# Weights' steps of the paired heads placed by tile, memory of their own for the first x sums, and four more places for streamed weights

## What was changed

The steps of W_STEPS are in another order and are put behind single tiles (W_AT_TILE) and single products of the first pair (W_AT_PRODUCT). S1 and S2 lie in memory of their own, S3 and S4 in the place of two weight sums. Where two of the paired weights lay, four more places (EXTRA) hold parts of streamed weights in the last stage until the memory is needed for other things; loads are put up to five units ahead, and each unit takes the place that has been used least recently. The first three users of the ring of banks after the pairs wait for their own bank's last reader. In the last stage "state", "inter" and the steps behind them come later, the stores of the states are issued behind other weight units, and the scaling of the memory tokens is cut in four. The core of the diff:

```diff
-LEAD = 9
+AHEAD, EXTRA = 5, 4
...
 W_STEPS = (("load", "B11", 0, "R0"), ("load", "B12", 0, "R1"), ("load", "B22", 0, "R2"), ("load", "B21", 0, "R3"),
-           ("sum", "T1", 0, "Y0", "R1", "R0"), ("split", "B11", 0, "R0"), ("load", "B11", 1, "R0"), ("sum", "T2", 0, "Y1", "R2", "Y0"),
-           ("late",),
-           ("sum", "T3", 0, "Q0", "R2", "R1"), ("load", "B12", 1, "R1"), ("load", "B22", 1, "R2"),
-           ("split", "T2", 0, "Y1"), ("split", "T1", 0, "Y0"), ("split", "B21", 0, "R3"), ("sum", "T4", 0, "Y0", "Y1", "R3"), ("load", "B21", 1, "R3"),
-           ("sum", "T1", 1, "Y1", "R1", "R0"), ("split", "B11", 1, "R0"), ("sum", "T2", 1, "R0", "R2", "Y1"), ("sum", "T3", 1, "Q1", "R2", "R1"),
-           ("split", "T1", 1, "Y1"), ("sum", "T4", 1, "Y1", "R0", "R3"), ("split", "T2", 1, "R0"), ("split", "B21", 1, "R3"),
-           ("split", "T3", 0, "Q0"), ("split", "T3", 1, "Q1"),
-           ("last",), ("split", "T4", 0, "Y0"), ("split", "T4", 1, "Y1"), ("load", "B22", 0, "L0"), ("load", "B22", 1, "L1"),
-           ("split", "B22", 0, "L0"), ("split", "B22", 1, "L1"))
+           ("sum", "T1", 0, "Y0", "R1", "R0"), ("split", "B11", 0, "R0"), ("sum", "T2", 0, "Y1", "R2", "Y0"),
+           ("sum", "T3", 0, "Q0", "R2", "R1"), ("load", "B11", 1, "R0"),
+           ("split", "T2", 0, "Y1"), ("split", "T1", 0, "Y0"), ("split", "B21", 0, "R3"), ("sum", "T4", 0, "Y0", "Y1", "R3"),
+           ("load", "B12", 1, "R1"), ("load", "B22", 1, "R2"), ("sum", "T1", 1, "Y1", "R1", "R0"), ("split", "B11", 1, "R0"),
+           ("sum", "T2", 1, "R0", "R2", "Y1"), ("sum", "T3", 1, "Q1", "R2", "R1"), ("load", "B21", 1, "R3"),
+           ("split", "T1", 1, "Y1"), ("split", "T2", 1, "R0"), ("split", "B21", 1, "R3"), ("sum", "T4", 1, "Y1", "R0", "R3"),
+           ("split", "T3", 0, "Q0"), ("split", "T3", 1, "Q1"), ("load", "B22", 0, "L0"), ("load", "B22", 1, "L1"),
+           ("split", "T4", 0, "Y0"), ("split", "T4", 1, "Y1"), ("split", "B22", 0, "L0"), ("split", "B22", 1, "L1"))
+
+W_AT_TILE = (2, 2, 1, 1, 1, 0, 2, 2, 4, 2, 3, 2, 2, 0)
+W_AT_PRODUCT = (4, 1, 1, 1, 1)
+
...
-    late, last = W_STEPS.index(("late",)), W_STEPS.index(("last",))
-    early, middle, end = weights[:late], weights[late + 1:last], weights[last + 1:]
...
-        if i < 6:
-            jobs += early[len(early) * i // 6:len(early) * (i + 1) // 6]
-        else:
-            jobs += middle[len(middle) * (i - 6) // 7:len(middle) * (i - 5) // 7] if i < 13 else []
+        jobs += [weights.pop(0) for _ in range(W_AT_TILE[i])]
...
+                jobs += [("upd", 2 * PT - 1)] if j == P1 else [("keep", 1)] if j == P2 else []
+                jobs += [weights.pop(0) for _ in range(W_AT_PRODUCT[j])] if j < len(W_AT_PRODUCT) else []
             if j == P1 and q + 1 < PAIRS:
                 jobs.append(("pair_x", q + 1))
             jobs += {P1: [("upd", u - 2)], P6: [("upd", u - 1)]}.get(j, []) if q else []
...
-             ("rows", 1), ft("o", 2, 1), ("update", 1), ft("k", 2, 0), ft("k", 2, 1), ft("v", 2, 0), ("state", 2), ft("v", 2, 1), ft("z", 2, 0),
-             ("turn", 2), ft("z", 2, 1), ("scores", 2), ft("zx", 3), ft("qx", 0), ("inter", 2), ft("q", 3, 0), ("intra", 2), ft("q", 3, 1), ("den", 2),
...
+             ("turn", 2), ft("z", 2, 1), ("scores", 2), ft("zx", 3), ("state", 2), ft("qx", 0), ft("qx", 1), ("inter", 2), ft("q", 3, 0), ("intra", 2),
+             ft("q", 3, 1), ("den", 2), ft("qx", 2), ("back", 2), ("gated", 2), ("square", 2), ft("o", 3, 0), ft("o", 3, 1), ("norm", 2), ft("k", 3, 0),
...
+    places, held, use = [], {}, {}
+    ends = [jobs.index(("mem_split",))] * 2 + [jobs.index(("y_split", 0))] * 2
+    for s, (j, name) in enumerate(stream):
+        if s < STREAM_0 + STREAM:
+            p = s % STREAM
+        elif name[0] == "mv":
+            p = min((0, 1), key=lambda p: max(held.get(p, -1), held.get(p + 1, -1))) if name[1] % 2 == 0 else places[-1][0] + 1
+        else:
+            free = list(range(STREAM)) + [STREAM + n for n in range(EXTRA) if j < ends[n] and name[0] != "w_out"]
+            p = min(free, key=lambda p: (held.get(p, -1), p))
+        places.append((p, held.get(p)))
+        held[p] = s
...
-            at = max(stream[s - STREAM + 1][0], j - LEAD)
+            before = places[s][1]
+            at = max(stream[max(s - AHEAD, 0)][0], first_own if before is None else stream[before + 1][0])
         prep[at].append(("w", name, s))
...
-    sst = place("sst", [P, 4, 4, P])
-    assert at[0] <= end
+    s34 = place("s34", [P, 2, 4, P])
+    assert at[0] <= at_q_end
...
+    extra = place("extra", [P, EXTRA, 2, KD, P], F32R)
...
+    s2 = place("s2", [P, 4, P])
+    rewind(end)
+    sums_of = {"S1": s1[:, :, :], "S2": s2[:, :, :], "S3": s34[:, 0], "S4": s34[:, 1]}
...
-            if job[:2] == ("ft", "k") and job[2] >= 2 and job[3] == 0:
+            if job in (("ft", "v", 2, 1), ("ft", "z", 3, 0)):
                 h = job[2] - 1
                 store(C_own_out[h], Cf[:, :, :], "C_updated", 4 * h + 2, "C_stored")
                 store(C_smp_out[h], c0[:, :, :], "C_updated", 4 * h + 4, "c0_stored")
-            if job[:2] == ("ft", "v") and job[2] >= 1 and job[3] == 1:
-
-                h = job[2] - 1
+            if job in (("ft", "v", 1, 1), ("ft", "z", 2, 1), ("ft", "z", 3, 1)):
+
+                h = 0 if job[1] == "v" else job[2] - 1
                 sp.wait_ge(S["c0_stored"], 16 * (h + 1))
                 sp.wait_ge(S["products"], PRODUCTS)
                 sp.dma_start(c0[:, :, :], C_start[h + 1]).then_inc(S["c0_loaded"], 16)
...
-            s1, s2, s3, s4 = (sst[:, n] for n in range(4))
-            if q == 0:
-
-                pool.wait_ge(S["wt_low"], wt_split("T3", 1))
             pool.wait_ge(S["x_scaled"], steady(p + 1))
+            s1, s2, s3, s4 = (sums_of[f"S{n}"] for n in range(1, 5))
...
+                elif name == "S3":
+
+                    pool.wait_ge(S["wt_low"], wt_split("T3", 0))
                 if name in ("S2", "S4"):
...
-            if group_of("ft", "k", 1, 0) <= g < group_of("ft", "k", 1, 0) + RING:
-                pe.wait_ge(S["v1_made"], PAIRS)
+            if group_of("ft", "k", 1, 0) <= g < group_of("ft", "k", 1, 0) + RING - 1:
+
+                pe.wait_ge(S[{0: "k2_made", 1: "u3_made", 2: "v1_made", 3: "u3_made"}[g % RING]], PAIRS)
             wait(pe, freed(g), g // RING)
...
-                        act.wait_ge(*stream_used(item[2] - STREAM))
+                        before = PLACE_OF[item[1]][1]
+                        if before is None:
+                            act.wait_ge(S["products"], PRODUCTS)
+                        else:
+                            act.wait_ge(*stream_used(before))
...
             elif j == P7:
+                if q == 0:
+
+                    dve.wait_ge(S["wt_low"], wt_split("T4", 1))
                 dve.tensor_tensor(u3s[:, :], p1s[:, :], odd, ALU.add).then_inc(S["u3_made"], 1)
```

More of the change, by code:

```diff
@@ L126, in plan @@
         jobs += after.get(n, [])
-    last_of_head_0 = len(jobs) - 1
     steps = {0: ["den"], 1: ["back", "gated"], 2: ["square"], 3: ["norm"], 4: ["root"], 5: ["rows"], 6: ["update"]}
     weights = [(("wt",) + (n,)) for n in range(len(W_STEPS))]
-    late, last = W_STEPS.index(("late",)), W_STEPS.index(("last",))
-    early, middle, end = weights[:late], weights[late + 1:last], weights[last + 1:]
+    assert sum(W_AT_TILE) + sum(W_AT_PRODUCT) == len(W_STEPS)
     for i in range(PT):
@@ L146, in plan @@
             u = 2 * PT + 4 * q
-            if q == 0 and j == P1:
-                jobs += [("upd", 2 * PT - 1)] + end + [("keep", 1)]
+            if q == 0:
+                jobs += [("upd", 2 * PT - 1)] if j == P1 else [("keep", 1)] if j == P2 else []
+                jobs += [weights.pop(0) for _ in range(W_AT_PRODUCT[j])] if j < len(W_AT_PRODUCT) else []
             if j == P1 and q + 1 < PAIRS:
@@ L153, in plan @@
     u = 2 * PT + 4 * PAIRS
-    jobs += [ft("k", 1, 0), ("upd", u - 2), ft("k", 1, 1), ("upd", u - 1), ft("v", 1, 0), ("state", 1), ft("v", 1, 1), ft("q", 1, 0), ("turn", 1),
-             ft("q", 1, 1), ft("o", 1, 0), ("scores", 1), ft("o", 1, 1), ft("z", 1, 0), ("inter", 1), ft("z", 1, 1), ("intra", 1), ft("zx", 0), ("den", 1),
-             ft("zx", 1), ("back", 1), ("gated", 1), ft("zx", 2), ("square", 1), ft("q", 2, 0), ("norm", 1), ft("q", 2, 1), ("root", 1), ft("o", 2, 0),
-             ("rows", 1), ft("o", 2, 1), ("update", 1), ft("k", 2, 0), ft("k", 2, 1), ft("v", 2, 0), ("state", 2), ft("v", 2, 1), ft("z", 2, 0),
-             ("turn", 2), ft("z", 2, 1), ("scores", 2), ft("zx", 3), ft("qx", 0), ("inter", 2), ft("q", 3, 0), ("intra", 2), ft("q", 3, 1), ("den", 2),
-             ft("qx", 1), ("back", 2), ("gated", 2), ft("qx", 2), ("square", 2), ft("o", 3, 0), ("norm", 2), ft("o", 3, 1), ("root", 2),
-             ("update", 2), ("rows", 2)]
@@ L161, in plan @@
-    h = H - 1
[L162 to L166, removed]
```

(58 more changed lines are left out.)

## What the kernel has to compute

```python
def hybrid_layer(x, mem_k, mem_v, C0, n0, m0, conv0, g_norm, w_in, b_if, g_head, conv_w, conv_b, w_out):
    xn = rms_norm(x, g_norm)
    proj = xn @ w_in                                    # (T, 1024) @ (1024, 8200)
    (q, k, v, o_pre, z_ml, i_pre, f_pre, b_g, c_g, xc, z_cv, q_x, z_x) = split_in(proj)
    h, C, n, m = mlstm_chunkwise(heads(q), heads(k) * HD ** -0.5, heads(v), i_pre, logf, C0, n0, m0)
    h = rms_norm(jax.nn.sigmoid(heads(o_pre)) * h, g_head)
    y_ml = h.reshape(B, T, ML_WIDTH) * jax.nn.silu(z_ml)
    y_cv = b_g * conv3(c_g * xc) * jax.nn.silu(z_cv)
    y_xa = softmax_attention(q_x, mem_k, mem_v) * jax.nn.silu(z_x)
    y = jnp.concatenate([y_ml, y_cv, y_xa], axis=-1) @ w_out
    return (x + y, C, n, m, conv_new)
```

## The kernel as it stood

| | before |
|---|---|
| time, median of 3 runs | 765.76 us (764.01 to 767.6) |
| the profiled execution | 763.94 us, span of its slowest core 762.4 us |
| spans of the eight cores | 751.1 to 762.4 us |
| TensorE matmul busy | 688.9 us (90%) |
| VectorE / ScalarE / GpSimd busy | 460.7 / 351.6 / 163.7 us |
| TensorE busy, 200 to 345 us (head 1 and the first pair) | about 26 us less than the stretch |
| TensorE busy of 20 us, 260 to 280 us | 6.66 us, mean granted clock 0.66 |
| TensorE busy of 40 us, 600 to 640 us | 30.19 us, mean granted clock 0.96 |
| transfers | 86.79 MB, 114 GB/s over the span |

### One profiled run, no edit

One profiled execution on the slowest core, in us unless ns is written; L12 is line 12 of the kernel. 1 busy time (PEld: TensorE's weight loads), 2 busy tenths in 40 slices (PEclk: granted clock), 3 DMA queues, 4 the chain that ended last, 5 costly groups with the idle time before them and its releaser, 6 DMA issues.

```text
span 762.4 us, 13503 instructions; the slowest of 8 cores (751.1 to 762.4 us)
## 1 busy us (share of the span) xinstructions
PE 688.9 (90%) x4573; PEld 630.5 (83%) x4573; DVE 460.7 (60%) x811; ACT 351.6 (46%) x676; POOL 163.7 (21%) x105
## 2 busy tenths in 40 slices
PE   9999999999899657879999999899989878987795
PEld 7999999999778546658888888799989878877794
DVE  5786836677456356786555555475766577734443
ACT  5755433675234032443333334355646638454651
POOL 3233312000040034273345540000000011302330
PEclk9999999999999978989999999999999999999998
DMA  8335305354260423131111112445365353364251
GB/s 259 120 97 166 112 30 166 115 169 135 55 201 29 109 84 138 33 107 56 56 32 52 56 28 84 148 125 163 112 206 170 117 160 111 110 197 138 84 167 57
DMA packets 27907, 86.79 MB, mean 114 GB/s; under 512 B 3388, under 2 KB 5184, under 8 KB 27712
## 3 DMA queue, kind: packets, MB, share of 16 engines
q1 hardware_dynamic: 27392, 85.89, 36.7%
q10 hardware_dynamic: 448, 0.04, 0.0%
HBM read 81.67 MB, written 4.26 MB: 113 GB/s over the span
## 4 chain that ended last, share of the span: by engine, by line
PE 66%; DVE 12%; ACT 8%; issue 7%; DMA 5%; POOL 1%; DVEq 1%; SPq 0%; ACTq 0%; POOLq 0%
PE bank L826 22%; PE bank L828 21%; PE bank L827 21%; DMA xraw<-x_pre 3%; DVE streams L1539 2%; ACT streams L1191 2%; PE bank L887 2%; DMA raw<-w_all 1%; DVE xtl L1557 1%; ACT xth L1210 1%; POOL xraw L745 1%; ACT L1169 1%; DMA c<-C_start 1%; DVE c L1960 1%; DVE Cf L1960 1%
## 5 line engine op out<-in xcount | busy, mean ns | idle before, releaser
L826 PE MATMUL bank<-xnh,streams 128*128 128x264 f32 (+1 forms) x480 | 140.5, 293 | 15.2 <-DVE streams L1539 8.5
L827 PE MATMUL bank<-xnl,streams 128*128 128x264 f32 (+1 forms) x480 | 138.0, 287 | 0.0
L828 PE MATMUL bank<-xnh,streams 128*128 128x264 f32 (+1 forms) x480 | 137.5, 286 | 0.0
L826 PE MATMUL bank<-kvh,xth 128*128 128x256 f32 (+2 forms) x336 | 110.7, 329 | 22.0 <-DVE xtl L1557 22.0
L1539 DVE TENSOR_TENSOR streams<-raw,streams 128x1024 fp32r<-128x1024 f32 x75 | 94.6, 1264 | 58.6 <-ACT streams L1191 56.7
L745 POOL TENSOR_TENSOR xraw<-xraw,cols 128x1024 f32<-128x1024 f32 x40 | 84.3, 2112 | 207.6 <-DMA xraw<-x_pre 148.2
L828 PE MATMUL bank<-kvh,xtl 128*128 128x256 f32 (+2 forms) x336 | 109.3, 325 | 0.0
L827 PE MATMUL bank<-kvl,xth 128*128 128x256 f32 (+2 forms) x336 | 109.0, 324 | 0.0
L826 PEld LDWEIGHTS bank<-xnh,streams 128*128 128x128 f32 x480 | 91.7, 191 | 19.1 <-issue 18.7
L1191 ACT ACTIVATE streams<-raw 128x1024 fp32r<-128x1024 f32 x84 | 87.8, 1050 | 22.3 <-DMA raw<-w_all 13.6
L827 PEld LDWEIGHTS bank<-xnl,streams 128*128 128x128 f32 x480 | 91.8, 191 | 0.1
(11 more groups left out here) (436 smaller groups left out, 1596.6 us busy)
## 6 DMA issues: line engine op xcount, KB each, us to landing
raw<-w_all SPq DMA_DIRECT2D x91, 512.0 KB, 4.4
xraw<-x_pre SPq DMA_DIRECT2D x42, 512.0 KB, 4.7
wt_r<-w_all SPq DMA_DIRECT2D x8, 512.0 KB, 8.1
xo<-x_own SPq DMA_DIRECT2D x2, 532.0 KB, 9.8
xres<-x_own SPq DMA_DIRECT2D x1, 1056.0 KB, 6.6
c<-C_start SPq DMA_DIRECT2D x4, 258.0 KB, 5.6
C_own_out<-Cf SPq DMA_DIRECT2D x4, 258.0 KB, 2.7
C_smp_out<-c SPq DMA_DIRECT2D x4, 258.0 KB, 3.2
```

The source lines that it names most:

```text
L826: pe.matmul(out, lhs[0], rhs[0], start=first, stop=False, skip_group_check=True)
L827: pe.matmul(out, lhs[0], rhs[1], start=False, stop=False, skip_group_check=True)
L828: return pe.matmul(out, lhs[1], rhs[0], start=False, stop=last, skip_group_check=True)
```

## Expected

TensorE was taken to bound the kernel. Head 1 and the first pair give 16 us less 3 us, the last stage 5.5 us: 18.5 us off 765.76 is about 747, stated as 748 us, range 737 to 760.

## Measured

Slower: a run takes 0.87% more time than it did.

The changed kernel took 771.55 us (769.75 to 774.54, 9 runs), the kernel before 765.76 us (763.73 to 808.02, 9 runs). The ratio is 1.0087, with a 95% interval of 1.0063 to 1.0111: slower by 0.9%, about 6 us. The profiled execution of the changed kernel took 772.47 us; the span of its slowest core was 770.9 us and those of the others 755.1 to 767.2 us.

What follows compares the result with a forecast made beforehand.

Steps and rivals of the forecast that it cites:

- The new order of the heads' steps may cost 3 us: Last stage: a possible 3 us loss from the reordered heads' steps, taken off the gain, leaving 5.5 us there.
- In the last stage 7 us of the wait for streamed parts and 1.5 us of that for the last sums come back: Last stage: seven places and later stores win back 7 of 13.4 us for streamed parts, 1.5 of 2.7 for sums.
- Spreading the last splits over the first products, and the x sums made early, take 4 of 6.3 us: Pass of head 1 and first pair: spread splits and early S1 and S2 remove 4 of 6.3 us of waits.
- 3 to 4 us off the longest wait for an x tile, 7 us off the others: Head 1 and first pair: earlier x loads cut 3 to 4 of 13.3 us, and 7 of 8.7 us in shorter waits.
- The 3 us that I set aside for loads that meet: Pass of head 1 and first pair: loads that now meet cost 3 us of that stage's 16 us gain.
- the 2 us for the clock: Pass of head 1 and first pair: fewer pauses spare TensorE slow stretches (0.66 granted at 260 to 280 us), gaining 2 us.
- The rival I named: TensorE waits for states' steps; bunched loads lengthen the 260 us wait by some 10 us; 771 us, slower given 0.05.

## Review

### Why the prediction was wrong

The prediction was 748 us, range 737 to 760, with 5% for slower; the kernel became slower, 771.55 us. The main cause is the new order of head 3's steps in the last stage. In the changed kernel TensorE stands for 10.5 us, on every core, at the first output projection, until VectorE has copied head 3's state, and is granted a clock of 0.66 from 640 to 660 us. With the order of the whole last stage put back, and with it only the places of the states' stores and loads, the kernel took 758.94 us, 0.9923 of the kernel before; with head 3's block alone put back, 760.26 us, 0.9936. A second cause is a wait of 7.4 us for the last weight splits in the first pair: with two of these splits moved ahead of the pairs and the order left as changed, the kernel took 765.64 us.

- **The new order of the heads' steps may cost 3 us.** This step failed. I sized it as a discount and read nothing of the jobs ahead of the projection. The whole diff had it in plain sight (before and changed, cut):

```diff
-             ("mem_sum",), ft("v", h, 1), ("mem_root",), ("y_split", 0), ("turn", h), ft("z", h, 1), ("scores", h), ("mem_scale",),
-             ("y_split", 1), ft("qx", 3), ("inter", h), ("out", 0, 0), ("mem_split",), ("intra", h), ("out", 1, 0), ("den", h),
+             ft("z", h, 1), ("mem_scale",), ("scores", h), ("y_split", 1), ft("qx", 3), ("state", h), ("out", 0, 0), ("mem_split",), ("out", 1, 0),
...
+                        pe.wait_ge(S["C_taken"], 4 * H)
```

  The last line makes the first projection wait for the last state's copy. The job "state" stood behind head 3's second key unit before; now it stands directly ahead of that projection, with the memory scaling ahead of the scores, and the products with the state ("inter", 2.15 us of TensorE's work in the kernel before, 644.15 to 646.30 us) moved from ahead of the projection to behind it. So TensorE had nothing to do while VectorE worked off the memory scaling (4.14 us), the scores and the splits. The order cost 12.6 us, as the run with it undone shows. The wait is 10.5 us of that; and of the matmuls behind it the first 23 start 0.22 us apart and the later ones 0.12 us, at the low and the full granted clock, which by my estimate from these rows is 23 x 0.10 = 2.3 us more. Taking only the state earlier won 4.2 us by medians, 6.7 us by ratios, and left a wait of 4.41 us for the second part of y; taking both earlier left one of 5.50 us for the next weights.
- **In the last stage 7 us of the wait for streamed parts and 1.5 us of that for the last sums come back.** The first size was right: with only the order put back, the wait for streamed parts over the span is 6.0 us on every core, against 13.9 us before on the slowest core and 12.3 us as the median of the cores. So 6 to 8 us came back, all of it ahead of the second projection; the 5.5 us behind it stayed as before. In the changed kernel the wait fell further, to 0.5 us, but with head 3's order put back it is 6.0 us again: the last part was won only because TensorE came late, and is no gain. The wait for the last sums, 2.7 us, is gone, and nothing of it shows as time: in its place came waits for the parts of the first queries and values, so that TensorE waits a median of 3.6 us from 480 to 530 us, 4.6 us with the order put back, and 2.7 us before.
- **Spreading the last splits over the first products, and the x sums made early, take 4 of 6.3 us.** Wrong in direction. The 3.3 us for the first sums went, and the 3.0 us for x parts became 2.5 us, but a wait of 7.4 us came. VectorE and ScalarE work in the order of the jobs: the copy of the last block's high part stood behind the scaling of keys from v2s, which is summed only after the fifth product. ScalarE's rows in the changed kernel show it idle for 9.60 us, for a sum of VectorE, while the raw weights, whose load was issued at 313.54 us, had long been there:

```profile
341.81 0.51 ACT L1315 ACTIVATE kh<-v2s,wcol 128x256 fp32r<-128x256 f32 x1 [9.60 <-DVE v2s L1653]
342.23 0.40 ACT L1319 ACTIVATE vh<-v2s 128x256 fp32r<-128x256 f32 x1
342.53 0.19 ACT L1320 ACTIVATE vh<-augh 128x1 fp32r<-128x1 f32 x1
342.63 1.04 ACT L1286 ACTIVATE w_B<-wt_l 128x1024 fp32r<-128x1024 f32 x1
```

  The first pair took the median core 32.7 us instead of 27.7 us, and the lead fell from 7.0 us at the start of the pairs to 2.0 us after the first one. With two of the splits moved ahead of the pairs it took 28.2 us, and the kernel 5.9 us less than the changed one; even so the first pair was no shorter than before: the wait for the first x parts, right ahead of it, grew to 6.0 us, and behind it core 0 was granted a clock of 0.66 from 316 to 326 us. Five kernels of this study have the changed code up to the end of the pairs; they began the pairs 5 to 9 us ahead of the kernel before and ended them between 2.4 us ahead and 1.6 us behind. So next to nothing of what the pass of head 1 won reached the last stage. The other six pairs took about 1 us more than before; the cause of that stays open.
- **3 to 4 us off the longest wait for an x tile, 7 us off the others.** The first part held: the longest wait fell by 3.2 us (medians of the eight cores, 12.6 to 9.4 us), since the load still stands behind the store of head 0's states (257.07 us) and a weight load:

```profile
257.07 0.34 SPq L645 DMA_DIRECT2D C_smp_out<-c  x1
257.57 0.39 SPq L684 DMA_DIRECT2D wt_r<-w_all  x1
258.05 0.93 SPq L667 DMA_DIRECT2D xraw<-x_pre  x2
```

  The others gave 3.4 us, not 7: together 6.6 us, and 4.5 to 6.6 us over the five kernels with this code, against 10 to 11 us forecast. The 3 us that I set aside for loads that meet and the 2 us for the clock did not show as terms of their own; no run measured either by itself.

Even without the new order the forecast would have been too low. With both the order and the last splits repaired, the kernel took 755.15 us, 0.9884 of the kernel before, a gain of some 9 us, where I had summed up 21.5 us without the 3 us for the order. The term for the splits and x sums (4 us) and that for the x tiles (some 5 us too much) make up most of this; the rest stays open.

The rival I named was waits for the states' steps and bunched loads, with 771 us. Its first half, TensorE waiting for the states' steps, is the main cause, and could be read from the diff, so it deserved far more than 5%. Its second half did not come: the longest wait near 260 us became shorter, not longer by 10 us. That its time fits is luck, as the wait for the weight split stands where the loads should have cost.

### What to carry to other kernels

When steps are moved behind one another, follow the in-order queue of each engine up to the next place where the busiest engine must wait, and count what work that engine still has between the moved step and its user. A removed wait may be worth less than its length: where the engine that feeds it has further pieces in its queue, the next one can hold the busiest engine instead, as it did here twice. A list of small pieces that is spread over several products needs its last use checked in every queue that it passes, as a copy of 1 us behind a dependent step held TensorE for 7.4 us.

### What the runs showed of the hardware

Two operations of VectorE and GpSimd that meet in time hold each other up. VectorE's scaling of the memory tokens, with both operands in SBUF, took 4.14 us in the changed kernel, where GpSimd's split of a weight unit ran from 637.16 us for 3.07 us, and 2.29 us with head 3's order undone, where no split of GpSimd ran beside it. In the kernel before, VectorE's split of the memory tokens began first, at 651.34 us, and took 2.28 us; there GpSimd's split, begun at 652.08 us, took 3.81 us, and 2.38 us where it ran 12 us earlier.

```profile
637.16 3.07 POOL L806 TENSOR_TENSOR streams<-raw,streams 128x1024 fp32r<-128x1024 f32 x1 [11.60 <-ACT streams L1226]
```

```profile
639.51 2.38 POOL L780 TENSOR_TENSOR streams<-raw,streams 128x1024 fp32r<-128x1024 f32 x1 [18.35 <-ACT streams L1191]
652.08 3.81 POOL L780 TENSOR_TENSOR streams<-raw,streams 128x1024 fp32r<-128x1024 f32 x1 [10.19 <-ACT streams L1191]
```

The Trainium skill, SBUF — State Buffer, section SBUF: two separate sides, says that VectorE and GpSimd share a pair of ports as an exclusive lock, which an operation of VectorE with two inputs in SBUF also takes against one of GpSimd that reads SBUF, and that the loser is blocked for the whole instruction. The trace agrees: GpSimd's split ends at 637.16 + 3.07 = 640.23 us, and VectorE's scaling at 638.24 + 4.14 = 642.38 us, 2.2 us behind it, about its undisturbed length. So I estimate from these rows that at most 4.14 - 2.29 = 1.9 us of the 10.5 us came from that meeting; no run took it away alone.
